# Four gate rows spread over the partitions from a split sum instead of a full fp32 one

### What does this kernel compute?

```python
c_act = jax.nn.silu(c)
for i in range(DEPTH):
    mod = (c_act @ ada_w[i] + ada_b[i])[:, None, :]
    sh_a, sc_a, g_a, sh_f, sc_f, g_f = jnp.split(mod, 6, axis=-1)
    h = rms_norm(x, norm_g[i, 0]) * (1.0 + sc_a) + sh_a
    ...
    x = x + g_a * rms_norm(y, norm_g[i, 1])
    h = rms_norm(x, norm_g[i, 2]) * (1.0 + sc_f) + sh_f
    x = x + g_f * rms_norm(swiglu(h, ffn_w_in[i], ffn_w_out[i]), norm_g[i, 3])
```

### What was edited?

`ones_r`, the fp32r matrix of ones, grows from 128x2 to 128x128. ScalarE copies the gate's sum to an upper part (`gate_hi`), VectorE subtracts it for the lower part (`gate_lo`), and the spread becomes two fp32r matmuls for each half of the row, the upper and the lower part, in place of one in fp32. The parts lie in `h_hi`, `h_lo` in the attention and in `o_hi`, `o_lo` in the feed-forward stage.

```diff
-        ones_r = sb("ones_r", [P, 2], F32R)
+        ones_r = sb("ones_r", [P, P], F32R)
...
+        def gate_split(b):
+
+            return [h[:].rearrange("p a b -> p (a b)")[:, 0:D] for h in ((o_hi, o_lo) if b % 2 else (h_hi, h_lo))]
+
+        GATE_SLOT = (SLOT_GF, SLOT_GF, SLOT_GA, SLOT_GF)
...
-            def spread_row(banks, slot):
-
+            def spread_row(banks, b):
+
+                pe.wait_ge(gate_lo_ready, b + 1)
+                hi, lo = gate_split(b)
                 for c in range(2):
-                    last = T.matmul(ps[:, banks[c]], ones[:], ada_sum[:, slot, half(c)], start=True, stop=True)
+                    T.matmul(ps[:, banks[c]], ones_r[:], hi[:, half(c)], start=True, stop=False, skip_group_check=True)
+                    last = T.matmul(ps[:, banks[c]], ones_r[:], lo[:, half(c)], start=False, stop=True,
+                                    skip_group_check=True)
                 last.then_inc(ada_reduced, 1)
...
                 pe.wait_ge(pt_ready, pairs)
-                pe.wait_ge(ada_acc, 2 * (20 if l == 0 else 44))
-                spread_row((5, 6), SLOT_GF if l == 0 else SLOT_GA)
+                spread_row((5, 6), 2 * l)
                 attend(pairs)
...
                 gate_up(n, base + chunk)
-                pe.wait_ge(ada_acc, 2 * (24 if l == 0 else 48))
                 pe.wait_ge(mod_ready, 8)
-                spread_row(((FFN[l] + 1) % RING, MISC), SLOT_GF)
+                spread_row(((FFN[l] + 1) % RING, MISC), 2 * l + 1)
                 down(n + 2, base + chunk, (chunk - 1) % 2)
...
+            def gate_hi(b):
+
+                act.wait_ge(ada_acc, 2 * (20, 24, 44, 48)[b])
+                if b == 1:
+                    act.wait_ge(ada_reduced, 8)
+                else:
+                    act.wait_ge(slab_done, OPROJ[b // 2] + (KT // 2 if b == 3 else 0))
+                A.activation(gate_split(b)[0], ada_sum[:, GATE_SLOT[b]], ACT.Copy).then_inc(gate_hi_ready, 1)
...
-            A.activation(ones_r[:], ones[:, 0:2], ACT.Copy)
+            A.activation(ones_r[:], ones[:], ACT.Copy)
...
                 split_hi(n + 2)
+                gate_hi(2 * l)
                 copy_turned(pairs, (5, 6))
...
                         split_hi(n + 2)
+                        if chunk == FF_CHUNKS - 2:
+                            gate_hi(1)
                         gated(n)
...
                         split_hi(n + 2)
+                        if chunk == FF_CHUNKS - 2:
+                            gate_hi(3)
                         gated(n)
...
+            def gate_lo(b):
+                hi, lo = gate_split(b)
+                dve.wait_ge(gate_hi_ready, b + 1)
+                V.tensor_tensor(lo, ada_sum[:, GATE_SLOT[b]], hi.bitcast(F32), ALU.subtract).then_inc(gate_lo_ready, 1)
...
                 split_lo(n + 2)
+                gate_lo(2 * l)
                 split_lo(n + 3)
...
+                        if chunk == FF_CHUNKS - 2:
+                            gate_lo(1)
                         if chunk == FF_CHUNKS - 1:
                             gate_row(1, ((FFN[0] + 1) % RING, MISC), 9)
                             split_lo(n + 2)
...
+                        if chunk == FF_CHUNKS - 2:
+                            gate_lo(3)
                         if chunk == FF_CHUNKS - 1:
                             gate_row(3, ((FFN[1] + 1) % RING, MISC), 11)
                         split_lo(n + 2)
```

More of the change, by code:

```diff
@@ L268, in build @@
         c_pair_ready = sem("c_pair_ready")
+        gate_hi_ready, gate_lo_ready = sem("gate_hi_ready"), sem("gate_lo_ready")
         ada_hi_ready, ada_lo_ready = sem("ada_hi_ready"), sem("ada_lo_ready")
@@ L742, in reduce_tile @@
                     ts, to = slice(t * P, (t + 1) * P), ps[:, MISC, 2 * t:2 * t + 2]
-                    T.matmul(to, ada_hi[:, ts], ones_r[:], start=True, stop=False, skip_group_check=True)
-                    last = T.matmul(to, ada_lo[:, ts], ones_r[:], start=False, stop=True, skip_group_check=True)
+                    T.matmul(to, ada_hi[:, ts], ones_r[:, 0:2], start=True, stop=False, skip_group_check=True)
+                    last = T.matmul(to, ada_lo[:, ts], ones_r[:, 0:2], start=False, stop=True, skip_group_check=True)
                     if t == KT - 1:
```

### What did one profiled run look like?

One profiled execution on the slowest core, in us unless ns is written; L12 is line 12 of the kernel. 1 busy time (PEld: TensorE's weight loads), 2 busy tenths in 40 slices (PEclk: granted clock), 3 DMA queues, 4 the chain that ended last, 5 costly groups with the idle time before them and its releaser, 6 DMA issues.

```text
span 1019.2 us, 15585 instructions
## 1 busy us (share of the span) xinstructions
PE 940.8 (92%) x6301; PEld 861.1 (84%) x6301; DVE 683.6 (67%) x793; ACT 471.7 (46%) x599; POOL 37.3 (4%) x93
## 2 busy tenths in 40 slices
PE   1699998999999989999899999997997999999985
PEld 1699977999999979997789999996986999999864
DVE  5788877968767778887754444456895554555555
ACT  2254445434334345766554343434483544354553
POOL 2101100100000000000000000000000000000000
PEclk9799999999999999999999999998999999999988
DMA  8999960989779645655245556662444656665511
GB/s 336 369 329 325 342 227 36 356 296 338 272 268 364 233 151 165 207 209 170 75 165 176 196 174 214 200 217 92 143 152 139 197 175 193 181 203 187 178 69 41
DMA packets 127840, 213.00 MB, mean 209 GB/s; under 512 B 4673, under 2 KB 97970, under 8 KB 127794
## 3 DMA queue, kind: packets, MB, share of 16 engines
q1 hardware_dynamic: 116466, 168.82, 49.6%
q0 software_dynamic: 11328, 43.53, 11.6%
HBM read 211.28 MB, written 1.06 MB: 208 GB/s over the span
## 4 chain that ended last, share of the span: by engine, by line
PE 79%; DVE 9%; ACT 5%; DMA 4%; issue 2%; SPq 0%; DVEq 0%; ACTq 0%
PE ps L507 25%; PE ps L509 24%; PE ps L508 24%; DMA raw<-in_moba_w_qkv 3%; DVE w_lo L1238 2%; ACT w_hi L903 2%; DMA ada_raw<-in_ada_w 1%; DVE yg L1326 1%; DVE ada_sum L1250 1%; PE ps L694 1%; PE ps L580 1%; PE ps L595 1%; DVE h_lo L1338 1%; DVE yg L1333 1%; ACT h_hi L935 1%
## 5 line engine op out<-in xcount | busy, mean ns | idle before, releaser
L1238 DVE TENSOR_TENSOR w_lo<-raw,w_hi 128x2048 fp32r<-128x2048 f32 x145 | 331.8, 2290 | 202.5 <-ACT w_hi L903 202.3
L903 ACT ACTIVATE w_hi<-raw 128x2048 fp32r<-128x2048 f32 x145 | 276.7, 1910 | 245.3 <-PE ps L509 227.2
L507 PE MATMUL ps<-h_hi,w_hi 128*128 128x256 f32 x1312 | 376.9, 287 | 11.5 <-DVE h_lo L1338 9.7
L508 PE MATMUL ps<-h_lo,w_hi 128*128 128x256 f32 x1312 | 374.5, 285 | 0.0
L509 PE MATMUL ps<-h_hi,w_lo 128*128 128x256 f32 x1312 | 374.3, 285 | 0.0
L507 PEld LDWEIGHTS ps<-h_hi,w_hi 128*128 128x128 f32 x1312 | 255.2, 194 | 15.3 <-issue 11.4
L508 PEld LDWEIGHTS ps<-h_lo,w_hi 128*128 128x128 f32 x1312 | 255.2, 194 | 1.2
L509 PEld LDWEIGHTS ps<-h_hi,w_lo 128*128 128x128 f32 x1312 | 255.1, 194 | 0.0
L507 PE MATMUL ps<-w_hi,o_hi 128*128 128x512 f32 x264 | 106.0, 402 | 4.7 <-issue 1.7
L509 PE MATMUL ps<-w_hi,o_lo 128*128 128x512 f32 x264 | 103.5, 392 | 0.0
L508 PE MATMUL ps<-w_lo,o_hi 128*128 128x512 f32 x264 | 103.5, 392 | 0.0
(11 more groups left out here) (241 smaller groups left out, 964.5 us busy)
## 6 DMA issues: line engine op xcount, KB each, us to landing
raw<-in_ffn_w_in SPq DMA_DIRECT2D x44, 1024.0 KB, 5.2
ada_raw<-in_ada_w POOLq DMA_DIRECT2D x40, 1024.0 KB, 7.5
raw<-in_ffn_w_out SPq DMA_DIRECT2D x22, 1024.0 KB, 5.0
raw<-in_w_up SPq DMA_DIRECT2D x16, 1024.0 KB, 5.7
raw<-in_w_down SPq DMA_DIRECT2D x16, 1024.0 KB, 4.9
raw<-in_moba_w_qkv SPq DMA_DIRECT2D x12, 1024.0 KB, 8.5
raw<-in_diff_w_qkv SPq DMA_DIRECT2D x12, 1024.0 KB, 5.2
raw<-in_w_in SPq DMA_DIRECT2D x6, 1024.0 KB, 5.1
```

The source lines that it names most:

```text
L507: T.matmul(out_ap, hi_s, hi_m, start=start, stop=False, skip_group_check=True)
L508: T.matmul(out_ap, hi_s, lo_m, start=False, stop=False, skip_group_check=True)
L903: A.activation(w_hi[:, n.place], raw[:, n.place], ACT.Copy).then_inc(slab_hi, 1)
L1238: V.tensor_tensor(w_lo[:, n.place], raw[:, n.place], w_hi[:, n.place].bitcast(F32), ALU.subtract).then_inc(slab_lo, 1)
```

### How long did it take before?

| | |
|---|---|
| time, median of three runs | 1021.24 us (1018.68 to 1021.30) |
| the profiled execution's own time, and its span | 1020.94 us, 1019.2 us |
| TensorE matmul, weight load | 940.8 us (92%), 861.1 us (84%) |
| VectorE | 683.6 us (67%) |
| ScalarE | 471.7 us (46%) |
| chain of waits, by engine | PE 79%, DVE 9%, ACT 5%, DMA 4% |

### Faster or slower?

New time over old: 1.0024, so close to no change.

The change is slower by a quarter of a per cent: 1023.60 us (median of 20 runs, 1020.09 to 1025.83) against 1020.88 us (median of 20 runs, 1018.68 to 1024.13), ratio 1.0024, 95% interval 1.0016 to 1.0032, or some 2.5 us. The profiled execution took 1022.52 us.

What follows compares the result with a forecast made beforehand. TensorE was taken to set the end, with 79% of the chain of waits. Feed-forward savings of 1.6 us against attention losses of 0.8, 1.4 and 0.5 us gave about +1 us: 1022.2 us, range 1019.5 to 1024.8.

Steps and rivals of the forecast that it cites:

- Slower, but within 0.3%: Whole kernel: about +1 us, to 1022.2 us; chance 0.81 of staying within 0.3%, 0.14 slower and 0.05 faster by more.
- Feed-forward spreads, 0.8 us saved at each: Two feed-forward spreads: four 0.23 us matmuls replace four 0.43 us passes, parts made earlier in idle time; 1.6 us saved together.
- The attention spread of layer 1, 1.4 us lost: Layer 1's attention: waiting for the lower part ends the spread 0.6 us later; low clock lasting into the attention adds 0.8 us.
- The attention spread of layer 0, 0.8 us lost, and 0.5 us for an even chance of a low clock: Layer 0's attention: spread ends at 137.45, not 136.65, 0.8 us lost; as likely as not, a 1 us low clock, counted 0.5.
- The sum: All four spreads: -1.6 + 0.8 + 1.4 + 0.5 = about +1 us, a tenth of a per cent.
- The way to the other side, -0.8 us and 1020.4 us: Strongest counter-case: clock returns as today, late attention spreads lose only idle time or find slack; -0.8 us, no separate chance given.

### Why was the prediction right, and what it mis-sized?

The main cause of the measured outcome (ratio 1.0024, about 2.5 us slower): at the two attention spreads TensorE waits for the lower part, 2.60 and 3.21 us idle in place of 0.90 us, and behind these pauses its granted clock falls to 1.2 GHz more often and for longer. That happens in layer 0 in two of three profiles with the longer pause and in none of four without it, in layer 1 in all three against one of four. The longer wait and the low clock cost more than the four shorter spreads gain. With the parts made ahead of the slab's split the wait is gone and the kernel is 3.3 us faster than before; with the wait left in and TensorE kept busy in it by matmuls on zeros it is 1.0 us faster, which is equal to before within the noise and 3.5 us below the change. Of the 5.7 us between the first of these and the change, some 3.5 us are thus the clock and the rest is idle time; each of these differences between two kernels has an interval of 1.5 to 2 us to either side.

- **Slower, but within 0.3%, at 1022.2 us in a range from 1019.5 to 1024.8.** Right: 1023.60 us, in the range and on the slower side. The size was short: +1.0 us was forecast and 2.5 us measured. The order of the work was read rightly as well: the part was expected 1.25 us long and came as 1.22 us, the spread of layer 0 to end 0.8 us later and ended 0.9 us later in the change's profile.
- **Feed-forward spreads, 0.8 us saved at each.** Right in the traces: 0.82 us at each, in every profile that has them. Each fp32 matmul stands there as two records 0.43 us apart, 0.86 us, against 0.23 us for one in fp32r. The Trainium skill, "FP8 and Floating Point Precision", section "TensorE Precision Notes", puts a true fp32 product at four passes through the array. The trace comes near it: the fp32 matmul takes 3.7 times as long as the fp32r one, and what the prediction calls a pass is one of the two records, not one of these four.
- **The attention spread of layer 1, 1.4 us lost.** The mechanism was right, the term mis-sized. It was made up of 0.6 us by the end of the spread and 0.8 us for a low clock in the attention. In the change's profile it was 2.45 us: 0.7 us by the end of the spread, 1.1 us in the attention, and 0.6 us in three slab matmuls behind it, for which the prediction had nothing; the clock stayed low until 486.4. By the times it is 3.9 us: so much faster is the change with this one spread put back to fp32. The step that fell short is taking the half clock of the old spread (3.64 us for its two fp32 matmuls) for a property of the kernel: in two other kernels that keep this spread as it was, behind the same idle 0.90 us, it took 1.98 us at the full clock. The 2.45 us are thus counted from a spread that was itself 1.7 us slow; from one at the full clock it would be some 4.1 us, an estimate that is near the 3.9 us. How often the kernel before has the low clock there isn't shown: its profiled execution, at 1020.94 us, is no slower than its median.
- **The attention spread of layer 0, 0.8 us lost, and 0.5 us for an even chance of a low clock.** The mechanism was right, the size not. Of three profiles with this wait, one kept the full clock and lost 0.9 us, two fell to half and lost 2.5 us; put back to fp32 alone, it makes the change 2.8 us faster.
- **The sum.** By the times, the two waits cost 3.9 and 2.8 us, and the feed-forward spreads alone gained 3.9 us; their balance, 2.8 us, is near the measured 2.5. The prediction's 1.3, 1.4 and 1.6 us gave 1.1: by the times both sides were too small, and that the errors partly cancelled is luck.
- **The way to the other side, -0.8 us and 1020.4 us.** It counts nothing for layer 1, though the prediction itself has the late spread there end 0.6 us later. No profile of the change shows slack behind these spreads that takes this up.

The kernels with the longer pause in layer 1 have a mean granted clock of 0.9693 (the change), 0.9705 (attention spreads alone) and 0.9702 (layer 0's put back), and those without it, or with TensorE busy in it, 0.9728 to 0.9748; before, it is 0.9721. The Trainium skill, "TensorE: Matmul & The Clock Gate", section "What's actually happening", says of TensorE's clock that "the default state is throttled, and activity releases the throttle". The runs agree: at the same wait the mean is 0.9743 with TensorE busy on zeros and 0.9693 with it idle. Not all of a low clock costs time: among the runs of the kernel before, 0.976 against 0.969 would be 7.1 us of TensorE at full speed, and these runs differ by 3.4 us. A straight line through all 55 runs of the kernel before gives 1.5 us for the 0.0028 between before and the change, an estimate; the clock is part of the 2.5 us and not all of it.

What stays open: why the feed-forward spreads alone gained 3.9 us where their own savings are 1.6 us. Between the profile of that kernel and that of before, most of the excess is at layer 1's attention spread, whose code is the same in both: with the feed-forward spreads alone it ran at the full clock, 1.98 us in place of 3.64, and the shift there is 1.7 us; 0.9 us more are at the norm behind it, and some 1 us is given back elsewhere. None of the eleven runs of that kernel has a granted clock under 0.973, where 36 of 55 of the kernel before do, so it isn't the one profile alone. Whether shifting the work by 0.8 us makes the low clock rarer was not tried. Open as well is why the attention spreads alone lost 2.7 us where the two waits, priced one by one, cost 6.7; the same 1.7 us may stand in both puzzles.

### What carries over to other kernels?

Before an operand is split for a faster matmul, ask when its second part is ready in the other engine's program order: here the same instructions made the kernel 2.5 us slower behind a slab's subtraction and 3.3 us faster ahead of it. A pause of TensorE is priced with the clock behind it, up to 1.6 us more in layer 0 and most of the loss in layer 1, and a wait that can't be moved can be filled with matmuls on zeros, which took back some 3.5 us here. A low clock in one profile need not be in the next: look at the granted clock of several runs before a stretch is taken as the starting point.

### What did the runs show that was not expected?

The same pause can be followed by either clock: 2.60 us idle ahead of the spread of layer 0 by 2.4 GHz in one execution and 1.2 GHz in another, 0.90 us ahead of that of layer 1 by 1.2 GHz in one and 2.4 GHz in two others. In the 55 runs of the kernel before, the granted clock lies between 0.969 and 0.976 and the time between 1018.5 and 1024.6 us: the 13 runs at 0.969 average 1022.2 us, the 13 at 0.971 1022.6 us, the nine at 0.976 1018.8 us. So equal runs of this kernel differ by several us, as much as the effect under study, and the longer times go with the lower clocks, if not in strict order.
